# Reordering the first stage of a two-layer decoder trunk: x first, the first modulation piece in two column halves

**Trace summary.** How to read it: one execution, slowest core, us unless ns; L and a number is a source line. 1 busy time by engine, 2 the same in 40 slices (tenths; PEclk the granted TensorE clock), 3 DMA queues, 4 the chain that set the end, 5 groups by cost and what they waited for, 6 DMA issues and landing times.

```text
span 987.3 us, 18833 instructions
## 1 busy us (share of the span) xinstructions
PE 951.0 (96%) x7106; PEld 916.5 (93%) x7106; DVE 813.4 (82%) x1238; ACT 422.6 (43%) x726; POOL 44.8 (5%) x62
## 2 busy tenths in 40 slices
PE   2997999999999999999999999999999999999998
PEld 2887889999999999999999999999999989998887
DVE  5886858987999778888788898888999986878964
ACT  3210125444565444333435444444555655743331
POOL 1000000010110000000000000000010100000000
PEclk9998999999999999999999999999999999999999
DMA  9999878898886878999857655544555546588962
GB/s 367 408 409 409 313 265 324 311 324 344 324 275 241 296 256 314 341 349 362 293 214 264 214 193 182 174 152 148 169 163 186 187 151 214 193 311 291 350 221 81
DMA packets 75620, 261.29 MB, mean 265 GB/s; under 512 B 7952, under 2 KB 8592, under 8 KB 75296
## 3 DMA queue, kind: packets, MB, share of 16 engines
q1 hardware_dynamic: 70336, 240.90, 68.8%
q10 hardware_dynamic: 2880, 10.49, 2.7%
q0 software_dynamic: 2336, 8.98, 2.5%
HBM read 256.07 MB, written 4.19 MB: 264 GB/s over the span
## 4 chain that ended last, share of the span: by engine, by line
PE 72%; DVE 18%; DMA 5%; ACT 2%; issue 2%; SPq 0%; DVEq 0%; ACTq 0%
PE bank L813 13%; PE bank L815 13%; PE bank L814 13%; PE bank L871 7%; DVE wlo L1183 6%; DVE acc L1193 5%; PE bank L958 4%; PE bank L960 4%; PE bank L961 4%; PE bank L834 3%; DMA Y<-ada_units 3%; DVE Y L1410 2%; PE bank L832 2%; PE bank L905 2%; DMA ada<-ada_units 2%
## 5 line engine op out<-in xcount | busy, mean ns | idle before, releaser
L472 ACT ACTIVATE whi<-raw 128x1024 fp32r<-128x1024 f32 x256 | 270.2, 1060 | 388.8 <-PE bank L815 234.7
L1183 DVE TENSOR_TENSOR wlo<-raw,whi 128x1024 fp32r<-128x1024 f32 x256 | 310.0, 1222 | 85.4 <-ACT whi L472 84.3
L813 PE MATMUL bank<-hhi,whi 128*128 128x256 f32 x912 | 263.2, 289 | 2.3 <-ACT T L719 0.9
L814 PE MATMUL bank<-hlo,whi 128*128 128x256 f32 x912 | 258.6, 284 | 0.0
L815 PE MATMUL bank<-hhi,wlo 128*128 128x256 f32 x912 | 258.6, 284 | 0.0
L1193 DVE SCALAR_TENSOR_TENSOR acc<-ada,cact,acc 128x1024 f32<-128x1024 f32 x152 | 194.9, 1282 | 23.6 <-DMA ada<-ada_units 16.3
L813 PEld LDWEIGHTS bank<-hhi,whi 128*128 128x128 f32 x912 | 175.6, 193 | 5.1 <-issue 3.1
L814 PEld LDWEIGHTS bank<-hlo,whi 128*128 128x128 f32 x912 | 175.6, 193 | 0.1
L815 PEld LDWEIGHTS bank<-hhi,wlo 128*128 128x128 f32 x912 | 175.5, 192 | 0.0
L958 PE MATMUL bank<-whi,hhi 128*128 128x256 f32 x512 | 146.7, 287 | 0.0
L960 PE MATMUL bank<-whi,hlo 128*128 128x256 f32 x512 | 144.8, 283 | 0.0
(11 more groups left out here) (191 smaller groups left out, 1207.5 us busy)
## 6 DMA issues: line engine op xcount, KB each, us to landing
raw<-w_slabs SPq DMA_DIRECT2D x260, 512.0 KB, 4.5
ada<-ada_units SPq DMA_DIRECT2D x160, 512.0 KB, 6.6
raw<-w_slabs ACTq DMA_DIRECT2D x20, 512.0 KB, 6.8
V<-ada_units SPq DMA_DIRECT2D x16, 512.0 KB, 10.3
Y<-ada_units SPq DMA_DIRECT2D x16, 512.0 KB, 10.8
X<-xT SPq DMA_DIRECT2D x1, 2048.0 KB, 12.3
x_dram<-X POOLq DMA_DIRECT2D x4, 512.0 KB, 4.7
outT<-X POOLq DMA_DIRECT2D x3, 512.0 KB, 5.5
```

The source lines that it names most:

```text
L472: act.activation(whi[:, slot], raw[:, slot], ACT.Copy).then_inc(hi_done, 1)
L813: mm(out, whi[:, s, k, :], ahi[:, c, :], start=(c == 0), stop=False)
L814: mm(out, whi[:, s, k, :], alo[:, c, :], start=False, stop=False)
L1183: dve.tensor_tensor(wlo[:, s], source, whi[:, s].bitcast(F32), ALU.subtract)\
```

**Old kernel.**

| | us |
|---|---|
| median of 3 runs | 984.54 |
| lowest, highest | 982.02, 985.43 |
| the profiled execution, its span | 989.17, 987.3 |
| TensorE matmul busy | 951.0 (96%) |
| VectorE busy | 813.4 (82%) |
| ScalarE busy | 422.6 (43%) |

**Task.**

```python
def reference(x, c, norm_g, ada_w, ada_b, w_out, ev_w_in, ...):
    c_act = jax.nn.silu(c)
    for l in range(DEPTH):
        mod = c_act @ ada_w[l] + ada_b[l]
        shift, scl, gate_res = jnp.split(mod[:, None, :], 3, axis=-1)
        h = _rms(x, norm_g[l]) * (1.0 + scl) + shift
        if l % 2 == 0:
            z = h @ ev_w_in[e]
            u_a, q, k, v, g = jnp.split(z, _offsets(EVEN_WIDTHS), axis=-1)
            ...
        x = x + gate_res * ((y * jax.nn.silu(g)) @ w_out[l])
    return x
```

**Modification.** x is loaded ahead of all units, in four transfers with a semaphore each. The units of the first piece are loaded as two halves of the columns (rows of 2 KB, two blocks of 128 rows a unit), so chunks 0 and 1 start after eight units; VectorE adds them with `half_units`, which was there for the fourth piece. VectorE adds one unit of the next piece before it takes up a sum of this one. The lower parts of h (`lower_h`) move behind later adds. Slabs 0 and 1 are asked for when unit 6 has landed (before: unit 12), and slabs 3 to 9 stand in another order among the chunks of h. The counts of small warming products on TensorE change.

```diff
--- before.py
+++ after.py
@@ -159,7 +159,8 @@
                         for t in (SP, PTs))
 
 
-        par_in, x_in, pw_in = sem("par_in"), sem("x_in"), sem("pw_in")
+        par_in, pw_in = sem("par_in"), sem("pw_in")
+        x_in = [sem(f"x_in{i}") for i in range(4)]
         raw_in = [sem(f"raw_in{i}") for i in range(4)]
         y_in = [sem(f"y_in{i}") for i in range(2)]
         ada_in = [sem(f"ada_in{i}") for i in range(8)]
@@ -316,9 +317,20 @@
                     sp.dma_start(unit_at(n + u), ada_units[bass.ds(unit, 1)].rearrange("a p n -> p (a n)"))\
                       .then_inc(ada_in[unit_slot(n + u)], 16)
 
-            load_units(0, 6, None)
-            sp.dma_start(X[:], xT).then_inc(x_in, 16)
-            load_units(6, FIRST - 6, None)
+            def load_halves(half):
+                for u in range(8):
+                    n = 8 * half + u
+                    if n >= 8:
+                        sp.wait_ge(ada_done, n - 3)
+                    sp.dma_start(unit_at(n).rearrange("p (a n) -> p a n", a=2),
+                                 ada_units[2 * u:2 * u + 2, :, PIECE // 2 * half:PIECE // 2 * (half + 1)]
+                                 .rearrange("a p n -> p a n")).then_inc(ada_in[unit_slot(n)], 16)
+
+            for g in range(4):
+                sp.dma_start(X[:, 4 * g:4 * g + 4, :], xT[:, 4 * g:4 * g + 4, :]).then_inc(x_in[g], 16)
+            load_halves(0)
+            load_halves(1)
+            load_units(UNITS, FIRST - UNITS, None)
             load_slab(sp, UNSPLIT - 2, None)
             load_slab(sp, UNSPLIT - 1, None)
             load_spare(sp)
@@ -603,22 +615,21 @@
             n[0] += 1
             act.wait_ge(const, 1)
             warm(ACT.Sqrt)
-            act.wait_ge(x_in, 16)
             for j in range(KC):
+                if j % 4 == 0:
+                    act.wait_ge(x_in[j // 4], 16)
                 square_x(j, j)
             root(0, QT)
-            act.wait_ge(ada_in[unit_slot(12)], 16 * unit_uses(12, None))
+            act.wait_ge(ada_in[unit_slot(6)], 16)
             load_slab(act, 0, None)
             load_slab(act, 1, None)
             act.wait_ge(spread, 1)
             act.activation(DS[:, 0, 0:SEQ], XB[:, 0:SEQ], ACT.Copy).then_inc(r_copied, 1)
 
-            for g in range(3):
-                full_h(range(GROUP * g, GROUP * (g + 1)))
-                load_slab(act, 3 * g + 2, None)
-                load_slab(act, 3 * g + 3, None)
-                if g < 2:
-                    load_slab(act, 3 * g + 4, None)
+            for c0, c1, slabs in ((0, 2, (2,)), (2, 4, (3, 4)), (4, 8, (5, 6)), (8, 10, (7,)), (10, 12, (8, 9))):
+                full_h(range(c0, c1))
+                for w in slabs:
+                    load_slab(act, w, None)
             full_h(range(12, 14))
             full_h(range(14, 16))
             hi(12, None)
@@ -1023,30 +1034,45 @@
 
 
             pe.wait_ge(const, 3)
+            keep_warm(16)
             for i in range(KC):
                 x_stat(i)
-
-            for p in range(3):
-                if p:
-                    pe.wait_ge(ada_done, UNITS * p + 14 + 4)
-                reduce_piece(p)
-                if p == 0:
-                    spread_token(0)
-                keep_warm(6, M)
-                for c in range(GROUP * p, GROUP * (p + 1)):
-                    if c == 11:
-                        pe.wait_ge(ada_done, UNITS * 3 + 8 + 4)
-                        pe.wait_ge(mod_done, 3)
-                        for j in range(4):
-                            ins = reduce_part(3, j, half=True)
-                        ins.then_inc(half_sum, 1)
-                    unsplit_chunk(c)
+                keep_warm(1)
+            keep_warm(4)
+            spread_token(0)
+
+            def reduce_half(p, half):
+                pe.wait_ge(ada_done, UNITS * p + 8 * (half + 1) + 4)
+                if p and not half:
+                    pe.wait_ge(mod_done, p)
+                for j in range(4 * half, 4 * half + 4):
+                    ins = reduce_part(p, j, half=True)
+                if not half:
+                    ins.then_inc(half_sum, 1)
+
+            reduce_half(0, 0)
+            keep_warm(6)
+            unsplit_chunk(0)
+            unsplit_chunk(1)
+            reduce_half(0, 1)
+            keep_warm(4, M)
+            unsplit_chunk(2)
+            unsplit_chunk(3)
+            keep_warm(24, M)
+            reduce_piece(1)
+            keep_warm(6, M)
+            for c in range(4, 8):
+                unsplit_chunk(c)
+            reduce_piece(2)
+            keep_warm(4, M)
+            for c in range(8, 12):
+                if c == 11:
+                    reduce_half(3, 0)
+                unsplit_chunk(c)
             unsplit_chunk(12)
             unsplit_chunk(13)
-            pe.wait_ge(ada_done, UNITS * 4 + 4)
-            for j in range(4, HC):
-                reduce_part(3, j)
-            keep_warm(6, M)
+            reduce_half(3, 1)
+            keep_warm(4, M)
             unsplit_chunk(14)
             unsplit_chunk(15)
 
@@ -1258,7 +1284,7 @@
                 ins.then_inc(diag_ready, 1)
 
             def norm_x(layer, j):
-                if layer or j not in (12, 13):
+                if layer or j not in (0, 1, 12, 13):
                     dve.wait_ge(gain_ready, 4 * layer + j // GROUP + 1)
                 if layer and j % 4 == 0:
                     dve.wait_ge(store[j // 4], 16)
@@ -1422,51 +1448,63 @@
             dve.wait_ge(const, 5)
             seq(dve.reciprocal(rc[:], rc[:]))
             settle()
-            def group_of_h(g, unit):
-
-                j = GROUP * g
-                keep_piece(g)
-                make_gain(0, g)
-                norm_x(0, j)
-                norm_x(0, j + 1)
-                unit(0)
-                lower_h(0, j)
-                norm_x(0, j + 2)
-                unit(1)
-                lower_h(0, j + 1)
-                norm_x(0, j + 3)
-                unit(2)
-                lower_h(0, j + 2)
-                unit(3)
-                lower_h(0, j + 3)
-
-            def first_half():
-                dve.wait_ge(half_sum, 1)
-                seq(keep_cols(3, 0, 4))
+            def first_half(p):
+                dve.wait_ge(half_sum, 1 + p // 3)
+                seq(keep_cols(p, 0, 4))
                 settle()
-                seq(gain_cols(0, 3, 0, 1))
+                seq(gain_cols(0, p, 0, 1))
                 settle()
-                make_h(0, range(12, 14))
+                norm_x(0, GROUP * p)
+                norm_x(0, GROUP * p + 1)
+
+            def second_half(p):
+                keep_piece(p, first=4)
+                make_gain(0, p, h0=1)
+                norm_x(0, GROUP * p + 2)
+                norm_x(0, GROUP * p + 3)
+
+            def whole(p):
+                keep_piece(p)
+                make_gain(0, p)
+                for j in range(GROUP * p, GROUP * (p + 1)):
+                    norm_x(0, j)
 
             dve.wait_ge(acc_zero, 1)
-            add_units(0, 16, None)
+            half_units(0, 6)
             dve.wait_ge(stat_done, KC)
             rsqrt(0, QT, M[:, 0:QT], D_MODEL)
             token_diag()
+            half_units(6, 2)
+            half_units(8, 1)
             dve.wait_ge(r_copied, 1)
-            for p in (1, 2):
-                dve.wait_ge(acc_zero, p + 1)
-                group_of_h(p - 1, lambda i: add_units(UNITS * p + i, 1, None))
-                add_units(UNITS * p + 4, 12, None)
+            first_half(0)
+            half_units(9, 7)
+            dve.wait_ge(acc_zero, 2)
+            add_units(UNITS, 1, None)
+            second_half(0)
+            add_units(UNITS + 1, 15, None)
+            dve.wait_ge(acc_zero, 3)
+            add_units(2 * UNITS, 1, None)
+            whole(1)
+            for j in range(8):
+                lower_h(0, j)
+                add_units(2 * UNITS + 1 + j, 1, None)
+            add_units(2 * UNITS + 9, 7, None)
             dve.wait_ge(acc_zero, 4)
-            group_of_h(2, lambda i: half_units(48 + i, 1))
-            half_units(52, 4)
-            half_units(56, 2)
-            first_half()
-            half_units(58, 6)
-            keep_piece(3, first=4)
-            make_gain(0, 3, h0=1)
-            make_h(0, range(14, 16))
+            half_units(48, 1)
+            whole(2)
+            for j in range(8, 12):
+                half_units(49 + j - 8, 1)
+                lower_h(0, j)
+            half_units(53, 3)
+            half_units(56, 1)
+            first_half(3)
+            half_units(57, 7)
+            lower_h(0, 12)
+            lower_h(0, 13)
+            second_half(3)
+            lower_h(0, 14)
+            lower_h(0, 15)
 
 
             def plain(w, t):
```

**Predicted.** The prediction took transferred bytes, with DMA full at 409 GB/s, to set the third sum. Gains of 2 (earlier sum), 0.8 (fewer warming products) and 1 (clock), less 1 (late slab 7), made about 3 us: 981.5 us, range 976.5 to 986.

**Effect.** Run time stayed within half a per cent, up by 0.50%.

The changed kernel takes 990.57 us (7 runs, 989.29 to 991.87) against 985.46 us for the kernel before (7 runs): ratio 1.0050, interval 1.0032 to 1.0067, about 5 us slower. Executions of the kernel before spread from 982.02 to 988.54 us and its profiled one, at 989.17, lies above them all, so the two profiled spans (987.3 and 987.5) do not show the difference; stages have to be compared.

What follows compares the result with a forecast made beforehand.

Steps and rivals of the forecast that it cites:

- bytes set the third sum: Ahead of the third sum: full DMA engines (409 GB/s) set its time; holding slab 7 back lands units about 2.6 us sooner.
- the third sum would come 2 us earlier: At the sum ahead of chunk 8: estimated 2 us earlier, the largest gain in the forecast, though VectorE has little slack.
- the split adds: On VectorE, first piece: two adds for each unit in column halves, about 4 us more over 16 units.
- a wait of 3.54 us for the first sum: On VectorE: its wait for the first sum, 3.54 us in the kernel before, would be mostly filled.
- warming products only save time: On TensorE before chunk 8: fewer warming products, 2.91 us in the kernel before, save about 0.8 us.
- chunks 0 to 3 earlier give nothing by themselves: On TensorE: starting these chunks sooner gains nothing, because chunks 4 to 7 wait again for the second sum.
- fewer warming products and a shorter pause save time behind the sum: Around the third sum: 0.8 us from warming products; about 1 us from less lower clock (72 products 17.16 against 15.79 us).
- the time would rise if the split adds were not hidden: Opposite case: slower 2 KB rows and unhidden adds put the third sum 2 us later, giving 987.5 us; slower had chance 0.18.
- TensorE waiting for slab 7: In the opposite case, slab 7 stalls TensorE too; the main forecast charged about 1 us for late arrival in chunk 9.

**Why the prediction was wrong.**

The change was forecast 3 us faster, at 981.5 us; it is about 5 us slower, 990.57 against 985.46 (ratio 1.0050, and 1.0036 in a second measurement).

**The main cause.** VectorE, which adds up the modulation pieces, is 7.0 us behind when the first piece is done: it starts later because x is loaded first, takes two adds for a unit in column halves, and waits 2.85 us for the statistics of x (the sums of squares that normalise it). TensorE cannot make that up: the sum of the second piece comes at 68.28 us against 62.61, and the sum of the third, which chunks 8 to 11 of h wait for, at 96.59 us. The late start of TensorE on chunks 4 to 7 leaves no slack there: between the two sums it now works 28.3 us with one gap of 0.25 us. The lower clock behind the pause of 4.91 us ahead of the second sum takes 4.0 of them (that sum, the warming products and chunks 4 to 7 take 3.58, 2.91 and 21.92 us where the kernel before took 1.84, 1.58 and 20.99), but VectorE's own last add for the third sum ends only at 96.54, so both limits stand at the same place. In all, the third sum stands at 96.59 and 95.87 us in two traces of the changed kernel, against 92.53 and 93.15 in two of the kernel before, and 90.98 and 91.83 in traces of versions of it in which one load alone was moved. Eight chunks of h come behind that sum.

Over all eleven traces of this study, the time goes with the start of chunk 14, near the end of the stage: execution time less that start lies between 852.8 and 855.6 us in every one (989.29 - 136.38 = 852.91 for the changed kernel, 984.52 - 129.87 = 854.65 for the kernel before with x loaded first). So the loss lies ahead of chunk 14 and not in later stages. By that rule the median of 985.46 us stands for chunk 14 at about 131.5 us (129.9 to 132.7), an estimate, where the changed kernel has it at 136.38 and 135.55. The two traced executions of the kernel before, at 989.17 and 990.09 us, were themselves long ones, with a pause of 5.50 and 5.11 us ahead of the third sum and half the clock behind it. Against the first of them the changed kernel even wins 2.2 of the 4.06 us back behind that sum, and the gap in chunk 14 looks like 1.85 us instead of some 5.

**That bytes set the third sum.** Borne out in part. In the traced executions of the kernel before, the adds ahead of that sum wait for units; with the load of slab 7 (1 MB of input weights) alone put off until chunks 8 and 9 of h were made, the sum came at 90.98 instead of 92.53 us and the time fell by some 1.5 us, not clear of noise (ratio 0.9982, 0.9960 to 1.0003). But with only x loaded first, in an execution of 984.52 us, VectorE waited for no unit of that piece and the sum came at 91.83. The gain needs a VectorE that keeps up.

**That the third sum would come 2 us earlier.** This is the step that failed: it came 4.06 us later. VectorE's account was mis-sized. It was charged 4 us for the split adds (two for each unit of the first piece), and credited with most of a wait of 3.54 us for the first sum. (By the profile that wait ended with ScalarE's copy of the statistics, for which TensorE's products stood behind the sum; the change moves them ahead of it.) In the trace it is 7.0 us behind when the first piece is done (second unit of the next piece from 47.11 us, before 40.09), and the terms are: the split adds, 16 x 0.25 = 4.0; a first wait for data of 7.16 us, now that x is loaded ahead of all units, from which the first add starts at 11.75 us, where before it started at 5.36 and waited 4.44 later, together 1.95 more; a wait of 2.85 us for the statistics of x; less 2.4 us of waits for sums (3.54 before, 0.39 and 0.77 now); the rest, 0.6 us, small operations. The prediction had the first and the fourth of these about right. (Its 4 us do not follow from the 1.6 and 1.28 us that it gave, which make 5.1; a whole unit with its gap takes 1.39.) The later start and the wait for the statistics, 4.8 us together, it did not have at all. The second sum is 5.67 us late, chunk 4 starts at 74.42 instead of 66.04, and with chunks 4 to 7 ending at about 96.3 us the slack that TensorE had ahead of the third sum is used up.

**That warming products only save time.** The prediction counted only the fewer ones ahead of chunk 8. The new ones among the statistics of x had been left out. In the changed kernel TensorE's granted clock falls to half (1.2 GHz) at about 15 us, while those products and the statistics keep it busy 12.00 of 12.00 us from 12 to 24 us, and the pair of a statistic and its warming product takes 1.28 instead of 0.67 us; the statistics end at 24.3 us and VectorE waits. At 0.67 us a pair, 16 pairs from 9.41 us would end at about 20.1 us, an estimate, ahead of the 21.49 us at which VectorE asks for them. Without the early warming products VectorE has no wait there, and the time was 1.0014 and 1.0027 of the kernel before instead of 1.0050 and 1.0036: 0.9 to 3.6 us of the 4 to 5 went, by the pair that is compared, and most of the intervals overlap. The third sum came at 95.66 us in one trace of that version and at 97.45 in another, a long execution of 991.51 us, so the gain is in the times and not clear in that sum. Where nothing waits for the statistics the low clock costs nothing that shows: the same products added to the kernel before with x first, where VectorE asks for the statistics only after 16 adds, gave a clock of 0.67 and 0.50 and a time of 987.13 us against 987.59.

The Trainium skill ("TensorE: Matmul & The Clock Gate", Part 1) says that activity gives the full clock and idleness takes it away. The pauses of about 5 us ahead of the third sum in the kernel before, with half the clock behind them, agree; the fall at 15 us in an engine that is busy throughout does not, and there the measurement decides.

**That chunks 0 to 3 earlier give nothing by themselves.** Right: chunk 0 starts 6.5 us sooner (33.62 against 40.13) and the second sum still comes late. With the early warming products out and the first piece in halves the second sum came at 67.87 us, where VectorE waited 3.97 us for units at 52 to 62 us; with the first piece whole, and without 24 further warming products ahead of that sum, it came at 64.85. That the slabs asked for earlier take the place of those units was argued, not isolated. The time was the same within noise, 988.98 and 988.80 us (ratios 1.0014 and 1.0017, on two chips): with the first piece whole the third sum came sooner (94.01 against 95.66), but behind a pause of 4.82 us and at the lower clock, and from that sum to chunk 14 it then took 41.2 instead of 38.5 us.

**That fewer warming products and a shorter pause save time behind the sum.** From the third sum to chunk 8 it took 3.57 instead of 6.10 us, 2.5 us less where 0.8 were forecast for the warming products alone: the sum and the products behind it ran at the full clock. Chunks 8 to 10 won nothing: the pause went (0.25 us), yet they took 17.49 us against 17.16, as the granted clock dropped behind the sum all the same (0.86 from 96 to 108 us). The 0.81 that the prediction read for them is the mean of the 12 us ahead of 96 us, and most of their work lies behind, at a mean of 0.77.

**That the time would rise if the split adds were not hidden.** The other way that was named, a third sum 2 us late and 987.5 us, had the direction and about half the size. Its condition, slower rows of 2 KB, is not what did it: behind its first add VectorE waited for no unit of the first piece. Its second part, TensorE waiting for slab 7, does not show in the changed kernel, and is 0.32 us in one of two traces without the early warming products.

**What stays open.** No version of the changed kernel came back to the time of the kernel before for certain, so the account above is read from the traces and only in part shown by a run. With the early warming products out some 1.3 to 2.7 us of loss remain (1.0014, 1.0027), with the first piece whole as well 1.0017 (0.9997 to 1.0037). x first alone is no clear loss (1.0011, 0.9995 to 1.0027). What is left in those versions, the order of VectorE's work (a unit ahead of each sum, the four chunks of a piece normalised at once, lower parts late) with the slab order, was not run alone.

**What to carry to other kernels.**

Before moving a wait, add up what the engine that feeds the next sum does from the start to that sum, term by term, the first wait for data included: an earlier first product is worth nothing if the pacing engine leaves that stretch later. Warming products are work in the engine's order: among short instructions that another engine waits for they delay that engine, and ahead of a sum that may already be ready they delay the sum (with the first piece loaded whole, 24 of them took 5.4 us ahead of a sum that was ready, and the kernel 993.61 us). And when executions of one kernel differ by as much as the effect, find the one event that tracks the time over all traces, here the start of chunk 14 (to within 2.8 us), before two spans are compared.

**What the runs showed of the hardware.**

The granted clock of TensorE fell while the engine was busy by the profile, as told above, in every version with the early warming products: 0.63 and 0.60 from 12 to 24 us in two traces of the changed kernel, 0.67 and 0.64 in two other versions, 1.00 in the versions without.

In the stretch in which the first piece and the first slabs are loaded, less moved with rows of 2 KB than with rows of 4 KB: from 12 to 24 and 24 to 36 us 391 and 397 GB/s with halves and 413 and 409 with whole units, both without early warming products. Units of the changed layout also take longer to issue from SyncE's queue: the first eight took 7.70 to 8.68 us in four traces with halves and 4.47 to 5.55 in four with whole units behind x. The difference is not even over the eight: the fifth and sixth took 2.60 us in the changed kernel and 0.99 as whole units, the first four about as long as whole ones (2.50 to 3.52 and 2.60 to 3.32). The queue's timeline of the changed kernel, two units of halves:
```profile
5.75 2.60 SPq L325 DMA_DIRECT2D V<-ada_units  x2
```
The same view of the version with the first piece whole and no early warming:
```profile
6.30 0.99 SPq L317 DMA_DIRECT2D V<-ada_units  x2
```
